# Attention scores in sets of three PSUM banks, with one bank for outputs and one for fills

**Trace summary.** How to read it: one execution, slowest core, us unless ns; L and a number is a source line. 1 busy time by engine, 2 the same in 40 slices (tenths; PEclk the granted TensorE clock), 3 DMA queues, 4 the chain that set the end, 5 groups by cost and what they waited for, 6 DMA issues and landing times.

```text
span 1964.3 us, 38588 instructions; the slowest of 8 cores (1947.0 to 1964.3 us)
## 1 busy us (share of the span) xinstructions
PE 1850.7 (94%) x13312; PEld 953.8 (49%) x13312; DVE 826.2 (42%) x1863; ACT 975.4 (50%) x1550; POOL 443.4 (23%) x710
## 2 busy tenths in 40 slices
PE   1889999989999999998889999999999999999998
PEld 1445555545555555555544444444444444444443
DVE  3357777776232435546655222222222232222212
ACT  5467777589999999887841212121221212121111
POOL 3356666612011122323433000000000000000000
PEclk9889999999999999999989999999999999999999
DMA  8865884313243434566655522121213212120201
GB/s 252 188 146 122 187 182 119 108 40 109 58 79 98 90 98 111 122 162 155 167 179 177 170 95 56 65 70 49 86 33 98 52 67 67 52 84 22 86 1 65
DMA packets 124358, 204.74 MB, mean 104 GB/s; under 512 B 70904, under 2 KB 83416, under 8 KB 120280
## 3 DMA queue, kind: packets, MB, share of 16 engines
q1 hardware_dynamic: 117944, 160.00, 27.6%
q0 software_dynamic: 6224, 42.27, 10.9%
HBM read 170.61 MB, written 53.84 MB: 114 GB/s over the span
## 4 chain that ended last, share of the span: by engine, by line
PE 82%; ACT 5%; issue 3%; DVE 3%; DMA 3%; POOL 2%; SPq 1%; DVEq 0%; ACTq 0%; POOLq 0%
PE banks L110 81%; ACT PT L116 4%; DMA waf<-w_ada 2%; PE banks L113 1%; SPq L145 1%; DVE ybs L136 0%; DMA W<-w 0%; DMA g_scr<-gp 0%; DVE mixt L127 0%; DVE bst L136 0%; ACT xn L116 0%; POOL rqk L119 0%; DMA bb<-b_ada 0%; DVE r L119 0%; DVE Q L130 0%
## 5 line engine op out<-in xcount | busy, mean ns | idle before, releaser
L116 ACT ACTIVATE PT<-banks 128x1024 bf16<-128x1024 f32 (+2 forms) x588 | 506.5, 907 | 80.0 <-PE banks L110 72.7
L110 PE MATMUL banks<-Q,KT 96*128 96x512 bf16 (+3 forms) x1152 | 338.1, 364 | 21.2 <-ACT PT L116 15.1
L116 ACT ACTIVATE sgt<-banks 128x512 bf16<-128x512 f32 x176 | 105.1, 597 | 477.3 <-PE banks L110 477.3
L110 PE MATMUL banks<-h2T,Wg 128*128 128x512 bf16 x1408 | 332.6, 379 | 1.4 <-DVE mixt L127 1.4
L110 PE MATMUL banks<-h2T,Wu 128*128 128x512 bf16 x1408 | 332.6, 379 | 0.0
L110 PE MATMUL banks<-Wd,h1T 128*128 128x512 bf16 x1408 | 305.2, 379 | 0.0
L119 DVE TENSOR_TENSOR h1T<-banks,sgt 128x512 bf16<-128x512 f32 x176 | 121.7, 692 | 426.2 <-PE banks L110 426.0
L110 PE MATMUL banks<-W,hT 128*128 128x512 bf16 (+2 forms) x1280 | 267.0, 358 | 7.9 <-DMA W<-w 6.6
L110 PEld LDWEIGHTS banks<-V,PT 128*128 128x128 bf16 x4070 | 197.6, 98 | 120.5 <-issue 11.7
L110 PE MATMUL banks<-V,PT 128*128 128x65 bf16 x4070 | 220.9, 193 | 7.9 <-issue 4.3
L110 PEld LDWEIGHTS banks<-h2T,Wg 128*128 128x128 bf16 x1408 | 137.6, 98 | 167.6 <-issue 1.9
(11 more groups left out here) (173 smaller groups left out, 1866.8 us busy)
## 6 DMA issues: line engine op xcount, KB each, us to landing
xt<-x SPq DMA_DIRECT2D x64, 512.0 KB, 4.5
x_scr<-xt SPq DMA_DIRECT2D x32, 512.0 KB, 3.7
xb<-x_scr SPq DMA_DIRECT2D x32, 512.0 KB, 3.3
out<-xb SPq DMA_DIRECT2D x31, 512.0 KB, 2.6
xa<-x_scr SPq DMA_DIRECT2D x28, 512.0 KB, 3.9
wadab<-w_ada POOLq DMA_DIRECT2D x8, 1024.0 KB, 11.0
waf<-w_ada SPq DMA_DIRECT2D x3, 2048.0 KB, 20.9
wdb_scr<-wd POOLq DMA_DIRECT2D x5, 1024.0 KB, 12.2
```

Source lines behind the costliest of these rows:

```text
L110: return self.e.matmul(out, lhsT=lhsT, rhs=rhs, start=start, stop=stop, **kw)
L116: return self.e.activation(out=out, in_=in_, func=func, **kw)
```

**Starting point.**

| | before |
|---|---|
| time, median of 3 runs | 1963.34 us (1962.09 to 1965.49) |
| the profiled execution: time, span | 1965.91 us, 1964.3 us |
| PE, PEld, ACT, DVE, POOL busy | 94%, 49%, 50%, 42%, 23% |
| chain that ended last | PE 82%, ACT 5%, issue 3%, DVE 3%, DMA 3% |
| 500 to 600 us: PE, ACT, DVE busy | 92.86, 95.03, 28.66 us |
| 700 to 800 us: PE, ACT, DVE busy | 98.85, 92.88, 45.57 us |

**Task.**

```python
def block(args):                      # one block of queries
    q_blk, start = args
    s = einsum('bhqd,bhkd->bhqk', q_blk, kt) * scale
    s = where(k_idx[None, :] <= q_idx[:, None], s, -inf)
    p = softmax(s, axis=-1)
    return einsum('bhqk,bhkd->bhqd', p, vt)
o = lax.map(block, ...)               # S = 4096
mix = concatenate([rmsnorm(o), y_ret], axis=-1) @ w_out
x = x + g1 * rmsnorm(mix)
f = (silu(h @ w_gate) * (h @ w_up)) @ w_down
```

**Modification.** For `si` 0 to 4, but for head 0 of `si` 0, an item becomes three score banks and one exponential of up to 1536 columns. The two short pieces of the diagonal (128 and 384 columns) share a bank. In this stretch score sets are (0,1,2) and (3,4,5), all heads' outputs go to bank 6, and all fills to bank 7. The other items keep their form. The products with V follow the scores by two items and not three, in all blocks. PT has four buffers of 1536 columns in place of six of 1024. Fills stop for an item when a group has come to its end.

```diff
+def width(si, h):
+    return 1 if short(si) else 3 if si < 5 and (si, h) != (0, 0) else 2
 ...
+            if width(si, h) == 3:
+                slots = [[(kb, 0)] for kb in range(k + 1)] + [[(k + 1, 128), (k + 3, 384)], [(k + 2, 256)]]
+                it = [... for x in range(0, k + 3, 3)]
 ...
-LAG = 3
-ALT = 64
+LAG = 2
+ALT = HEAD0 = 16
 ...
-        self.PT = [sb("PT", o, 1024, BF16) for o in (Z + 48 * K, Z + 50 * K, R, R + 2 * K, R + 4 * K, R + 6 * K)]
+        self.PT = [sb("PT", o, 1536, BF16) for o in range(Z + 48 * K, Z + 60 * K, 3 * K)]
 ...
-    pairs = Ring(((0, 1), (2, 3)), free)
-    ones = Ring(((0,), (1,)), free)
-    acc = Ring((4, 5), free)
+    scores = {3: Ring(((0, 1, 2), (3, 4, 5)), free), 2: Ring(((0, 1), (2, 3)), free), 1: Ring(((0,), (1,)), free)}
+    accum = {3: Ring((6,), free), 2: Ring((4, 5), free)}
+    accum[1] = accum[2]
 ...
             if si == 5:
+                fr.banks = (6, 7)
 ...
+            turn = i > 1 and wide == 3 and width(*ITEMS[i - 2][0:2]) == 2
+            if turn:
+                put_pv(i - LAG)
+            p.append(("S", i, scores[wide].take("e", i)))
 ...
-            if i == 15:
-                fr.banks, fr.n = (6, 7), 0
+            if i == HEAD0 - 1:
+                fr.banks, fr.n = (7,), 0
 ...
                 done += 1
+                if wide == 3 and i < b and (fill[done - 1][0] == "opre" or isinstance(fill[done - 1][-2], int) and fill[done - 1][-3] == fill[done - 1][-2] - 1):
+                    break
 ...
-            if i >= 6:
-                act.wait_ge(*G["pv"].at(i - 6))
+            if i >= 4:
+                act.wait_ge(*G["pv"].at(i - 4))
 ...
-            act.act(m.pt(i)[:, 0:n], m.PP[bks[0] // 2][:, bks[0] % 2 * 512:bks[0] % 2 * 512 + n], AF.Exp, scale=SCALE).then_inc(*G["e"].up(i))
+            act.act(m.pt(i)[:, 0:n], m.PP[:, bks[0] * 512:bks[0] * 512 + n], AF.Exp, scale=SCALE).then_inc(*G["e"].up(i))
```

More of the change, by code:

```diff
@@ L157, in __init__ @@
         self.PP = psum
-        self.PS = [p[:, i * 512:(i + 1) * 512] for p in psum for i in range(2)]
+        self.PS = [psum[:, i * 512:(i + 1) * 512] for i in range(8)]
         self.PB = [p.bitcast(BF16) for p in self.PS]
@@ L234, in __init__ @@
         self.rv = [sb("rv", R + 7 * K + i * K, 512, BF16) for i in range(4)]
-        self.scm = [sb("scm", o, 512, BF16) for o in (R + 19 * K, Z + 30 * K)]
+        self.scm = [sb("scm", o, 512, BF16) for o in (R + 19 * K, Z + 33 * K)]
         self.bd = [sb("bd", R + 20 * K + i * K, 512, BF16) for i in range(3)]
@@ L263, in __init__ @@
         self.qt = [sb("qt", Z + 44 * K + i * 2 * K, 512, F32) for i in range(2)]
-        self.PT = [sb("PT", o, 1024, BF16) for o in (Z + 48 * K, Z + 50 * K, R, R + 2 * K, R + 4 * K, R + 6 * K)]
-        self.PTx = [self.Q[1][:, i * 1024:(i + 1) * 1024] for i in range(2)]
+        self.PT = [sb("PT", o, 1536, BF16) for o in range(Z + 48 * K, Z + 60 * K, 3 * K)]
+        self.PTx = [self.Q[1][:, i * 1536:(i + 1) * 1536] for i in range(2)]
         self.Wo = [sb("Wo", R + 8 * K + i * 2 * K, 1024, BF16) for i in range(8)]
@@ L300, in pt @@
     def pt(self, i):
-        return self.PTx[i % 6 - 4] if i < ALT and i % 6 > 3 else self.PT[i % 6]
+        return self.PTx[i % 4 - 2] if i < ALT and i % 4 > 1 else self.PT[i % 4]
     def rg(self, lst, m, tb):
@@ L404, in score_items @@
             k = 4 * s
-            if short(si):
+            if width(si, h) == 3:
+                slots = [[(kb, 0)] for kb in range(k + 1)] + [[(k + 1, 128), (k + 3, 384)], [(k + 2, 256)]]
+                it = [tuple((b * 512 + (384 if n else 0), kb, c0) for b, slot in enumerate(slots[x:x + 3]) for n, (kb, c0) in enumerate(slot)) for x in range(0, k + 3, 3)]
+            elif short(si):
                 it = [((0, kb, 0),) for kb in range(k + 1)] + [((0, k + 1, 128), (384, k + 3, 384)), ((0, k + 2, 256),)]
@@ L518, in a_plan, with put_pv @@
              14: (None, [("gs", 31), ("yn", 31), ("ys", 31)])}
-    pairs = Ring(((0, 1), (2, 3)), free)
-    ones = Ring(((0,), (1,)), free)
-    acc = Ring((4, 5), free)
+    scores = {3: Ring(((0, 1, 2), (3, 4, 5)), free), 2: Ring(((0, 1), (2, 3)), free), 1: Ring(((0,), (1,)), free)}
+    accum = {3: Ring((6,), free), 2: Ring((4, 5), free)}
+    accum[1] = accum[2]
     accs = {}
     first = [0] + [x + 1 for x in LAST]
+    def put_pv(i):
+        si, h, parts, begin, end = ITEMS[i]
+        if begin:
+            accs[si, h] = accum[width(si, h)].take("hd", (si, h))
+        p.append(("PV", i, accs[si, h] if begin else (accs[si, h][0], [])))
     fill, total, done, spent = [], 0, 0, 0
@@ L554, in a_plan @@
             si, h, parts, begin, end = ITEMS[i]
[L555 to L561, removed]
+            wide = width(si, h)
+            turn = i > 1 and wide == 3 and width(*ITEMS[i - 2][0:2]) == 2
+            if turn:
+                put_pv(i - LAG)
+            p.append(("S", i, scores[wide].take("e", i)))
+            sbank = p[-1][2]
+        if i >= LAG and not (i < len(ITEMS) and turn):
+            put_pv(i - LAG)
         if i < len(ITEMS):
@@ L1027, in act_attend @@
             si, h, parts, begin, end = ITEMS[i]
-            n = parts[-1][0] + 512 - parts[-1][2]
+            n = max(o + 512 - c0 for o, kb, c0 in parts)
             act.wait_ge(*G["s_full"].at(i))
-            if i >= 6:
-                act.wait_ge(*G["pv"].at(i - 6))
+            if i >= 4:
+                act.wait_ge(*G["pv"].at(i - 4))
+            elif i == 1:
+                act.wait_ge(*G["rqk"].at(31))
             elif i == 2:
-                act.wait_ge(*G["rqk"].at(31))
-            elif i == 4:
                 act.wait_ge(*G["bw"].at(4))
-            if i == ALT:
+            if i == ALT + 2:
                 act.wait_ge(*G["ro_full"].at(31))
                 act.wait_ge(*G["u_full"].at(31))
-            act.act(m.pt(i)[:, 0:n], m.PP[bks[0] // 2][:, bks[0] % 2 * 512:bks[0] % 2 * 512 + n], AF.Exp, scale=SCALE).then_inc(*G["e"].up(i))
+            act.act(m.pt(i)[:, 0:n], m.PP[:, bks[0] * 512:bks[0] * 512 + n], AF.Exp, scale=SCALE).then_inc(*G["e"].up(i))
         elif kind == "opre" and yT_sig(a[0]) == "yT_act":
@@ L1304, in dve_attend @@
             dve.wait_ge(*G["pv"].at(i))
-            if i == LAST[0] // 8:
+            if i == HEAD0 - 1:
                 dve.wait_ge(*G["ym"].at(31))
@@ L1886, in build @@
     with contextlib.ExitStack() as ctx:
-        psum = [ctx.enter_context(nc.psum_tensor(f"banks{i}", [128, 1024], F32))[:, :] for i in range(4)]
+        psum = ctx.enter_context(nc.psum_tensor("banks", [128, 4096], F32))[:, :]
         G = Sigs(nc, ctx, counts)
```

**Outcome.** The kernel now needs 2.5% more time.

| | before | after |
|---|---|---|
| time, median | 1962.71 us (1957.22 to 1965.49, 4 runs) | 2013.37 us in four runs (2010.56 in the three undisturbed ones, 2007.92 to 2016.18) |
| ratio | | 1.025, 95% interval 1.023 to 1.0271 |
| the profiled execution: time, span | 1965.91, 1964.3 us | 2010.56, 2009.0 us |
| PE, PEld, ACT, DVE, POOL busy | 94, 49, 50, 42, 23% | 92, 48, 48, 41, 22% |
| mean granted clock, slowest core | 0.988 | 0.985 |

The change made the kernel slower by 2.5%, or about 49 us. Some executions, of every kernel here, are disturbed by a lower granted clock on one die; every ratio leaves them out, and where only two runs are left, both are given. Differences of the experiments are taken against 1963 us for the kernel before and 2012 us for the kernel after (1963 times the ratio of 1.025), and are good to about 1 us.

The account below looks back on a forecast made before the run. The prediction took ScalarE to set the pace in the five long blocks. Its terms, -17 (fewer exponentials) - 5 (idle time) + 7 (fill bank) + 2 (output bank) = -13 us, gave 1950 us, range 1934 to 1967 us.

Parts of the forecast that it names:

- 155 fewer exponentials save some 17 us: ScalarE in the five long blocks: each exponential instruction costs 0.11 us of pace, columns stay unchanged, so 17 us come off.
- a group waits "some 0.5 us" for the bank: Single fill bank, block 0: the next key group comes about 1.0 us later and waits; some 40 groups give back 7 us.
- the room of 0.7 us: TensorE's spare time during a wide exponential, 0.5 us before; uneven fills should cost less, taking back 5 idle us.
- one output bank costs 2 us: A head's first PV waits for the reciprocal and 0.43 us product, mostly behind the scores between them: 2 us more.
- the shorter lag costs nothing: Products with V following scores by two items: no cost, as scores already wait for the same exponential.
- The way to the other side: Busy VectorE empties single banks late; TensorE waits some 65 us, half not hidden: about 1976 us; slower had chance 0.18.

**Why the prediction was wrong.**

It forecast 13 us faster and the kernel became 49 us slower. The main cause is the single PSUM bank for fills. Each key or query group must wait until VectorE has made the two casts, 1.39 us, of the group ahead of it, and these waits came to 39.6 us (7.0 us before); TensorE works in order, so the scores behind that group are late too, and ScalarE starves. In the old kernel, with nothing changed but that bank and the stop of fills at a group's end, the time rose by 73 us. In the changed kernel, with the bank freed after one cast of 0.69 us to SBUF, from which the other two are then made, it fell by about 24 us. With score sets of three and two banks in turn, which leave one bank over, the changed kernel took 1996 us with that bank given to fills and 2041 us with it given to outputs.

- That ScalarE sets the pace in the long blocks, and that 155 fewer exponentials save some 17 us of it: right in size. ScalarE's busy time fell by 14 us, and the wide item runs at 1.40 us against the 1.39 us forecast. The wide items were even a gain of 43 us where everything else of the change was in place: with items of 1024 columns the changed kernel takes 2055 us, not 2012. A share of that may be that longer items give the fill bank more time between groups, which wasn't tried by itself: the waits for key and query casts are 39.6 us with wide items and 49.9 us without.
- That a group waits "some 0.5 us" for the bank and that this gives back "about 7 us": this is the step that failed. The lone fill bank cost 73 us where it was changed alone. The prediction's own figures, some 40 groups by 0.5 us, make 20 us of waiting, and it says no reason for counting a third of that. It priced key groups in block 0 only, and put query groups and the output projection's at nothing. The mean of the 49 waits for key and query casts was 0.81 us, those for the projection's copies came to 9.1 us more, and waits came in every changed block. Block 0 lost 22 us, block 1 gained 2, and blocks 2 to 4 lost another 26 us.
- That the room of 0.7 us while an exponential runs would hide uneven fills, and give 5 us back: wrong in kind. TensorE's spare time lies after the fills, while it waits for the next bank to be emptied. A wait of 0.8 to 1.4 us in the middle of an item is longer than that room, and in block 0 two items in a row with one (0.45 and 1.11 us) left ScalarE idle for 2.13 us. ScalarE's waits for TensorE from 400 to 950 us went from 47.8 to 105.5 us.
- That one output bank costs 2 us, mostly hidden: mis-sized by far. With that change alone the kernel took 28 us more, of which up to some 10 us are lost clock. I counted the reciprocal and the product, 0.6 us, and not where they stand in VectorE's order. The timelines of VectorE and TensorE of the kernel after show it at the end of head 16:

```profile
656.69 0.69 DVE L136 BATCH_NORM_STATS2 bst<-mixt 128x6 f32<-128x512 f32 x1
...
659.17 1.41 DVE L127 SCALAR_TENSOR_TENSOR mixt<-mixt,bag,G1b 128x512 f32<-128x512 f32 x2 [1.15 <-POOL bag L119]
660.50 0.17 DVE L142 RECIPROCAL rc<-banks 128x4 f32<-128x4 f32 x1
660.78 0.42 DVE L119 TENSOR_TENSOR Y<-banks,rc 128x256 f32<-128x256 f32 x1
```

```profile
657.32 0.47 PE L110 MATMUL banks<-V,PT 128*128 128x65 bf16 x10
658.11 0.81 PE L110 MATMUL banks<-Q,KT 96*128 96x512 bf16 x3 [0.33 <-ACT PT L116]
661.35 0.52 PE L110 MATMUL banks<-V,PT 128*128 128x65 bf16 x12 [2.43 <-DVE Y L119]
```

  The head's last products with V end at about 657.8 us. The reciprocal stands behind the output projection's statistics, a wait of 1.15 us for GpSimd and two scalings of 0.7 us, and starts at 660.50 us. TensorE stands 2.43 us. The Trainium skill (PSUM — Partial Sum Buffer, section "Engine vs sequencer instructions") calls VectorE's queue strictly first in, first out, and the trace agrees: the bank's read waits out a GpSimd result that it does not need.
- That the shorter lag costs nothing: not tried alone. The two banks, each tried alone, cost 73 and 28 us, 101 us together; both with the shorter lag and the fewer buffers cost 92 us, which leaves no sign of a cost, though the terms overlap and a small one could hide.
- The way to the other side that the prediction named, VectorE emptying the single banks late, is what happened. It was given 0.18 and a time of 1976 us; the time is 36 us above that.

In one sum: +73 us for the fill bank and +28 us for the output bank, which overlap to +92 us, less 43 us for the wide items, gives +49 us.

What stays open is how the 73 us of the lone fill bank come about in detail (TensorE's waits for VectorE add up to some 78 us there and those for ScalarE to 20 us, and a part of them is hidden), and what the stop of fills at a group's end and score sets of unequal size do by themselves. The clock has no part in the 73 us: it was 0.990 in that run and 0.988 before.

**What to carry to other kernels.**

Before a PSUM bank is taken from a double buffer, compare two intervals: from the last matmul of one user to the first of the next in TensorE's order, and the drain, counted as all instructions that must end before the bank is free, with what stands ahead of them in VectorE's queue. If the drain is the longer one, every use costs the difference in TensorE's order, and in these runs spare time elsewhere in the item did not pay for it. The cheaper exponential was worth some 15 ns for each bank (1.40 us for three against 0.965 us for two); the bank with one buffer cost 0.81 us in each of 49 waits. Freeing it with one instruction in place of two took the waits for key and query casts from 39.6 to 14.0 us.

**What the runs showed of the hardware.**

- Wider ScalarE instructions cost what the narrow ones let one expect: 1536 columns from three banks lasted 1.455 us, 1280 1.238, 1024 1.02, 256 0.38.
- A cast of 64x512 from PSUM took as long as one of 128x512 (0.69 us), so a bank that is drained in two halves of its partitions is held twice as long. From a bf16 tile in SBUF the 64x512 copies took 0.29 to 0.34 us.
- The granted clock fell after long stands of TensorE. After the 2.43 us at the output bank that end at 661.35 us it was 0.71, 0.50 and 0.94 of 2.4 GHz in the next three stretches of 2 us, and after one of 2.29 us that ends at 760.31 us 0.95, 0.50 and 0.70: some 3.5 us at the lower level of 1.2 GHz each time. The kernel before had 1.00 from 600 to 800 us. The second of the three stretches after the first stand, with busy time of PE, PEld, DVE, ACT and POOL in us, and then the clock:

```profile
664.00:666.00 2.00, 2.00 (x17) 1.12 (x15) 1.29 (x2) 1.08 (x2) 0.00 (x0) 0.50 0.56 221
```

  Over the span this is 0.985 against 0.988, or about 60 us at the lower level against 47 (twice the missing share of the span), so at most some 7 us of the 49. In stretches of 2 us from 420 to 960 us, the time at the lower level comes to some 7 us before, 20 us after, 27 us with one output bank alone and under 1 us with one fill bank alone. So up to some 10 us of the 28 us that the output bank cost alone are lost clock, and none of the fill bank's 73. The stands at the output bank that came before such falls were 1.9 to 2.4 us long; with one fill bank alone most of the stands of over 1 us were shorter than 1.4 us, and the clock stayed at 1.00 even after one of 2.14 us that ends at 770.11 us. The Trainium skill (TensorE: Matmul & The Clock Gate, section "A second HAM failure mode: psum-queue depth-cycling") tells of a kernel whose short idle times between groups of matmuls made the clock swing between its two levels; here the clock swung between them too, but after single stands and on a small scale.
